# Attention A: the output tail of a query block is deferred into the head loop of the next block

## The chip, the cores and the metric

The kernel runs on one Trainium2 chip, on all 8 of its cores. Each core does two of the 16 sequences by itself; the cores exchange nothing. The time is that of the slowest core, in microseconds (us) on the device.

## The reference

Two layers of a streaming encoder, then a final norm. Each layer has two groups of attention heads side by side; the change lies in group A. Shapes: 16 sequences of 2048 frames, model width 1024, A has 8 heads of 64, chunks of 64 frames.

```python
for i in range(DEPTH):                       # 2 layers
    xn = rmsnorm(h, norm_mix[i])
    z = xn @ w_in[i]                         # q_a, k_a, v_a, gate_a, and the inputs of group B
    # A: each 64-frame chunk attends to itself and the 8 chunks before it
    s = einsum(q_chunk, k_band) * 64 ** -0.5 + rel_bias[clipped distance]
    o_a = softmax(s) @ v_band
    o_b = mla_attention(...)                 # B: latent attention, block-causal
    mixed = concat([o_a * silu(gate_a), o_b * silu(gate_b)])
    h = h + mixed @ w_out[i]
    h = h + (p[i] @ w_pe[i]) * sigmoid(rmsnorm(h, norm_ple[i]) @ w_pg[i] + b_pg[i])
return rmsnorm(h, norm_final)
```

## The kernel before

A core works through its two sequences (s) and, in each, through two layers (l). A layer has four stages with a barrier of all engines between them: projections, attention A, attention B, and the output with the per-layer input. So attention A runs four times; each run is called a pass here.

In a pass the keys (kT) and values (vres) of the sequence are loaded into SBUF, and the loop `for pr in range(NT)` (L666) goes over 16 blocks of 128 queries. Block pr sees the key blocks pr-4 to pr, five of them from pr = 4 on; blocks 0 to 3 see one to four. A block has 8 heads (hh). For each head:

- `scores(hh, hh % 3)` (L675) multiplies keys and queries on TensorE, one matmul of 128 columns for each key block, into one of three pairs of PSUM banks: 0 and 1, 2 and 3, 4 and 5 (`SC`, L663).
- `softmax_pv` (L685) has ScalarE take the exponential out of that pair into one of four buffers PT, VectorE multiply 384 of the 640 columns by the exponential of the bias (Et), and TensorE multiply PT by the values, which carry a column of ones for the sum. The result of heads 0 to 3 lies in bank 6, that of heads 4 to 7 in bank 7.

The list `pend` keeps two heads between `scores` and `softmax_pv`. So the order on TensorE is scores 0, scores 1, scores 2, PV 0, scores 3, PV 1, and so on to scores 7, PV 5, PV 6, PV 7.

Behind the last head stands the tail (L721 to L731): for each of the two banks a reciprocal of the four sums (rcp) and a multiply into `on` on VectorE; then one VectorE instruction that multiplies `on` by half the gate `sgt` into `mx`; four transposes of `mx` on TensorE into bank 5; and a ScalarE copy from there into `mixTa`. Bank 5 belongs to the third pair of the scores.

Each engine runs its instructions in the order in which the program writes them. Waits come from `Region` objects: a reader waits for the last writer of a region, and a writer for the last writer and all readers since. `PR[i]` is the region of PSUM bank i.

At the head of a block SyncE's queue gets three loads for it (L670 to L672): the queries into qtA and qtB, the gates into sgt. Each has two buffers, so a load waits for the reads of the block two before.

Of the kernel before, what the change touches and what calls it, by code (L numbers as in the profile page):

```python
# [7 lines left out]
BF16 = mybir.dt.bfloat16  # L8
I32 = mybir.dt.int32
AF = mybir.ActivationFunctionType  # L10
# [145 lines left out]
def build_program(taps=()):  # L156
# [67 lines left out]
    def SB(stack, name, shape, dt):  # L224
        sbn[0] += 1
        return stack.enter_context(nc.sbuf_tensor(f"sb{sbn[0]}_{name}", shape, dt))
# [40 lines left out]
    with top:  # L267
# [86 lines left out]
        for s in range(2):  # L354
# [59 lines left out]
            for l in range(2):  # L414
# [213 lines left out]
                with contextlib.ExitStack() as ph23:  # L628
# [3 lines left out]
                    with contextlib.ExitStack() as ph:  # L632
# [9 lines left out]
                        PT = [SB(ph, f"PT{i}", [128, 640], BF16) for i in range(4)]  # L642
                        PT_r = [Region(f"PT{i}") for i in range(4)]
                        rcp = SB(ph, "rcp", [128, 8], F32)
                        rcp_r = Region("rcp")
                        on = SB(ph, "on", [128, 512], F32)
                        on_r = Region("on")
                        mx = SB(ph, "mx", [128, 512], BF16)
                        mx_r = Region("mx")
                        def load_slab(t):  # L650
                            sl = slice(t * SL, (t + 1) * SL)
                            dma(kT[:, :, sl], kTa_d[:, t, :, :], [kTa_r[c][t] for c in range(4)], [kAB_r[t]], f"d_kAB{t}")
# [10 lines left out]
                        SC = [0, 2, 4]  # L663
                        slotcol = {1: 0, 2: 128, 0: 256, 3: 384, 4: 512}
                        ptrot = Rot(range(4))
                        for pr in range(NT):  # L666
                            qb_ = pr % 2
                            qsrc = [qTa_r[c][pr // 4] for c in range(4)]
# [16 lines left out]
                            def softmax_pv(hh, sci):  # L685
                                b0 = SC[sci]
                                pi = ptrot.next()
                                cols = sorted(slotcol[b] for b in blocks)
                                runs = []
                                for cc in cols:  # L690
                                    if runs and runs[-1][1] == cc:
                                        runs[-1][1] = cc + 128
                                    else:
                                        runs.append([cc, cc + 128])
                                for (c0, c1) in runs:
                                    ACT(PT[pi][:, c0:c1], PSA[:, b0 * 512 + c0:b0 * 512 + c1], AF.Exp, [PR[b0], PR[b0 + 1]],
                                        [PT_r[pi]], scale=SCALE_A)
                                if 0 in blocks:
                                    w0, e0 = 256, 0
                                elif 3 in blocks:  # L700
                                    w0, e0 = 384, 128
                                else:
                                    w0, e0 = 512, 256
                                TT(PT[pi][:, w0:640], PT[pi][:, w0:640], Et[:, hh, e0:384], ALU.mult, [PT_r[pi], E_r], [PT_r[pi]])
                                ob = 6 + hh // 4
                                oc = (hh % 4) * 65
                                for bi, b in enumerate(blocks):
                                    j = pr - 4 + b
                                    col = slotcol[b]
                                    mm(PS[ob][:, oc:oc + 65], PT[pi][:, col:col + 128], vres[:, j, hh * 65:(hh + 1) * 65],  # L710
                                       bi == 0, bi == len(blocks) - 1, [PT_r[pi], vres_r[j // 4]], [PR[ob]], bi == len(blocks) - 1)

                            pend = []
                            for hh in range(8):
                                scores(hh, hh % 3)
                                pend.append((hh, hh % 3))
                                if len(pend) > 2:
                                    softmax_pv(*pend.pop(0))
                            while pend:
                                softmax_pv(*pend.pop(0))  # L720
                            for g in range(2):  # L721
                                ov = PS[6 + g][:, 0:260].rearrange("p (h d) -> p h d", d=65)
                                RECIP(rcp[:, g * 4:(g + 1) * 4], ov[:, :, 64], [PR[6 + g]], [rcp_r])
                                TT(on[:, g * 256:(g + 1) * 256].rearrange("p (h d) -> p h d", d=64), ov[:, :, 0:64],
                                   bc_last(rcp[:, g * 4:(g + 1) * 4], 64), ALU.mult, [PR[6 + g], rcp_r], [on_r])
                            STT(mx[:, :], on[:, :], 0.5, sgt[qb_][:, :], ALU.mult, ALU.mult, [on_r, sgt_r[qb_]], [mx_r])
                            for c in range(4):
                                tr(PSB[5][:, c * 128:(c + 1) * 128], mx[:, c * 128:(c + 1) * 128], ident_b[:], [mx_r, const_r],
                                   [PR[5]], c == 3)
                            ACT(mixTa[:, :, pr * 128:(pr + 1) * 128], PSB[5][:, 0:512].rearrange("p (c t) -> p c t", t=128),  # L730
                                AF.Copy, [PR[5]], [mixT_r[pr]])  # L731
                        if "dbg_mixa" in dbg and s == 0 and l == 0:
                            dma(dbg["dbg_mixa"], mixTa[:, :, :], mixT_r, [Region("d")], "d_dbg")
                        S.barrier()
# [291 lines left out]
```

How the kernel before makes its waits and increments, by code:

```python
                def body(h, ops=ops):  # L133
                    for fn, waits, incd in ops:
                        for (k, v) in waits:
                            h.wait_ge(sems[k], v)
                        if fn is None:
                            continue
                        ins = fn(h)
                        if incd is not None:
                            ins.then_inc(sems[incd[0]], incd[1])
```

## Time and profile before

| | |
|---|---|
| time of the kernel, median of 2 runs | 3667.2 us (3649.0 and 3685.39) |
| time of the profiled execution | 3644.9 us |
| span of the profile, slowest core | 3643.4 us (cores from 3614.6 to 3643.4) |
| TensorE matmuls busy | 2517.4 us, 69% of the span |
| VectorE busy | 1607.3 us, 44% |
| ScalarE busy | 1325.1 us, 36% |
| mean granted clock of TensorE, slowest core | 0.811 |

The profile is of one execution, on the slowest of its cores; the busy times and the rows further down are of that core. Busy shares are means over stages that differ. In the rows PE is TensorE, PEld its weight loads, DVE is VectorE, ACT is ScalarE, SPq the queue of SyncE. L258 and the like are the lines of helpers that all instructions of a kind share, so the tile names tell the places apart: PE with sb_qtA or sb_qtB are scores, PE with sb_vres is PV, PE with sb_mx are the transposes. The granted clock is a share of TensorE's 2.4 GHz.

### The profile page before, as it was taken

How to read it: one execution, taken by the hardware profiler on the slowest of the kernel's cores; microseconds unless marked ns; L12 is line 12 of the kernel's file. 1: busy time of each engine (PE TensorE's matmuls, PEld its weight loads, DVE VectorE, ACT ScalarE, POOL GpSimd, SP SyncE). 2: the span in 40 equal slices, each digit the busy share in tenths (PEclk: the TensorE clock that was granted, in tenths of full speed). 3: DMA queues.
4: the chain of work that ended last, by engine and by line, in shares of the span. 5: the costliest groups of instructions: out<-in, count | busy, mean ns of one | idle time of the engine just before them, and what ended most of it. 6: DMA issues, size and time to landing. Idle time of an engine off the chain costs nothing.

```text
span 3643.4 us, 52121 instructions; the slowest of 8 cores (3614.6 to 3643.4 us)
## 1 busy us (share of the span) xinstructions
PE 2517.4 (69%) x16960; PEld 1465.5 (40%) x16960; DVE 1607.3 (44%) x3113; ACT 1325.1 (36%) x2109; POOL 205.3 (6%) x569
## 2 busy tenths in 40 slices
PE   0397656488788656589725967466896967566896
PEld 0343336354343335354314433353543433453544
DVE  2434444215734444216664345342266345342275
ACT  1212235363413235363413122454533122454533
POOL 0100000100110000100002000001002000001000
PEclk9998766699888777699855978667997978567997
DMA  1564131502164131502036521205103521215102
GB/s 35 149 103 83 57 96 27 128 16 35 29 102 89 51 102 27 128 16 36 24 119 143 112 69 61 81 24 137 30 7 61 113 68 64 77 26 135 30 7 99
DMA packets 261638, 254.44 MB, mean 70 GB/s; under 512 B 94464, under 2 KB 233728, under 8 KB 259584
## 3 DMA queue, kind: packets, MB, share of 16 engines
q1 hardware_dynamic: 175488, 198.68, 17.4%
q0 software_dynamic: 85888, 52.44, 11.5%
q8 instruction: 144, 2.36, 0.3%
q14 instruction: 118, 0.97, 0.1%
HBM read 208.90 MB, written 94.57 MB: 83 GB/s over the span
## 4 chain that ended last, share of the span: by engine, by line
PE 55%; DVE 16%; ACT 9%; issue 7%; DMA 6%; SPq 4%; POOL 1%; DVEq 1%; ACTq 0%; POOLq 0%
PE psa L258 53%; SPq L255 4%; ACT sb_PT L229 4%; PE psa L262 3%; DMA sb_xs<-x 2%; ACT sb_sq L229 2%; DVE sb_on L232 2%; DMA y<-sb_yst 1%; DVE sb_PT L232 1%; DVE sb_mx L242 1%; DVE sb_f32a L232 1%; DMA sb_qn<-qb 1%; DMA sb_qtB<-qTa 1%; DVE sb_u L242 1%; DVE sb_onb L232 1%
## 5 line engine op out<-in xcount | busy, mean ns | idle before, releaser
L258 PE MATMUL psa<-sb_hbf,sb_wg 128*128 128x512 bf16 x1664 | 388.5, 398 | 22.6 <-ACT sb_vbaug L229 18.5
L229 ACT ACTIVATE sb_PTb<-psa 128x512 bf16<-128x512 f32 (+3 forms) x640 | 308.6, 531 | 216.2 <-PE psa L258 208.3
L229 ACT ACTIVATE sb_PT<-psa 128x640 bf16<-128x640 f32 (+2 forms) x576 | 312.7, 585 | 133.3 <-PE psa L258 114.7
L232 DVE TENSOR_TENSOR sb_PT<-sb_PT,sb_Et 128x384 bf16<-128x384 bf16 (+2 forms) x512 | 171.5, 337 | 378.9 <-ACT sb_PT L229 378.2
L258 PE MATMUL psa<-sb_wg,sb_hbf 128*128 128x512 bf16 x1536 | 334.5, 380 | 0.0
L258 PE MATMUL psa<-sb_qn,sb_kn 128*128 128x512 bf16 (+3 forms) x640 | 233.2, 372 | 105.8 <-DMA sb_qn<-qb 105.8
L258 PEld LDWEIGHTS psa<-sb_hbf,sb_wg 128*128 128x128 bf16 x1664 | 168.6, 102 | 238.6 <-issue 60.8
L258 PE MATMUL psa<-sb_vres,sb_PT 128*128 128x65 bf16 x2240 | 188.1, 221 | 85.4 <-DVE sb_PT L232 65.5
L258 PE MATMUL psa<-sb_hb,sb_wpg 128*128 128x512 bf16 x1024 | 247.0, 385 | 0.0
L249 DVE RECIPROCAL sb_rcpb<-psa 128x2 f32<-128x2 f32 x128 | 21.5, 168 | 487.2 <-PE psa L258 429.0
L258 PE MATMUL psa<-sb_qn,sb_krT 128*128 128x512 bf16 (+3 forms) x640 | 231.8, 370 | 0.0
L258 PE MATMUL psa<-sb_qtA,sb_kT 128*128 128x128 bf16 x1120 | 161.8, 300 | 91.6 <-DMA sb_qtB<-qTa 87.9
L258 PEld LDWEIGHTS psa<-sb_wg,sb_hbf 128*128 128x128 bf16 x1536 | 150.3, 98 | 182.2 <-issue 2.6
L258 PE MATMUL psa<-sb_dg,sb_ones_f 128*128 128x128 f32 x512 | 141.1, 424 | 107.4 <-DVE sb_dg L236 77.9
L258 PE MATMUL psa<-sb_vbres,sb_PTb 128*128 128x129 bf16 x2176 | 197.4, 223 | 23.7 <-DVE sb_onb L232 17.1
L262 PE MATMUL psa<-sb_ident_f,sb_xs 128*128 128x128 f32 x256 | 60.5, 418 | 215.7 <-DMA sb_xs<-x 215.7
L258 PEld LDWEIGHTS psa<-sb_vbres,sb_PTb 128*128 128x128 bf16 x2176 | 152.8, 99 | 101.5 <-issue 42.5
L258 PEld LDWEIGHTS psa<-sb_vres,sb_PT 128*128 128x128 bf16 x2240 | 136.5, 115 | 137.3 <-issue 132.1
L236 DVE TENSOR_SCALAR sb_f32a<-psa,sb_rcol 128x512 f32<-128x512 f32 x128 | 96.1, 750 | 163.6 <-PE psa L258 160.2
L258 PEld LDWEIGHTS psa<-sb_dg,sb_ones_f 128*128 128x128 f32 x512 | 109.1, 292 | 138.0 <-issue 137.9
L258 PE MATMUL psa<-sb_qtB,sb_kT 128*128 128x128 bf16 x1120 | 153.8, 288 | 0.0
L258 PEld LDWEIGHTS psa<-sb_qtA,sb_kT 128*128 128x128 bf16 x1120 | 112.8, 138 | 97.9 <-issue 97.4
(129 smaller groups left out, 3631.4 us busy)
## 6 DMA issues: line engine op xcount, KB each, us to landing
sb_wg<-w_in POOLq DMA_DIRECT2D x20, 1024.0 KB, 11.8
sb_xs<-x SPq DMA_DIRECT2D x32, 512.0 KB, 3.6
y<-sb_yst SPq DMA_DIRECT2D x32, 512.0 KB, 2.6
qb<-sb_ost SPq DMA_DIRECT2D x96, 128.0 KB, 1.7
va<-sb_vaug SPq DMA_DIRECT2D x64, 130.0 KB, 1.9
sb_vres<-va SPq DMA_DIRECT2D x16, 520.0 KB, 9.1
vb<-sb_vbaug SPq DMA_DIRECT2D x64, 129.0 KB, 2.3
sb_vbres<-vb SPq DMA_DIRECT2D x16, 516.0 KB, 12.3
```

Of the source, the lines that this page charges most:

```text
L229: S.op("act", lambda h: h.activation(out=out, in_=in_, func=func, **kw), reads=reads, writes=writes)
L232: S.op(eng, lambda h: h.tensor_tensor(out=out, in0=in0, in1=in1, op=op), reads=reads, writes=writes)
L236: S.op(eng, lambda h: h.tensor_scalar(out=out, in0=in0, scalar1=s1, scalar2=None, op0=op0), reads=reads, writes=writes)
L242: S.op(eng, lambda h: h.scalar_tensor_tensor(out=out, in0=in0, scalar=scalar, in1=in1, op0=op0, op1=op1), reads=reads, writes=writes)
L249: S.op("dve", lambda h: h.reciprocal(out=out, in_=in_), reads=reads, writes=writes)
L255: S.op(eng, lambda h: h.dma_start(out=out, in_=in_), reads=reads, writes=writes, dma_key=key)
L258: S.op("pe", lambda h: h.matmul(out, lhsT=lhsT, rhs=rhs, start=start, stop=stop, skip_group_check=skip), reads=reads, writes=writes, inc=last)
L262: S.op("pe", lambda h: h.transpose(out, in_, ident), reads=reads, writes=writes, inc=last)
```

## The change

The tail is split, and most of it is put later in the program.

- The reciprocal and multiply of a bank become a function `norm_half(g)`. Its first half, `norm_half(0)`, is written right behind the PV of head 3 of the same block.
- The rest, `norm_half(1)`, the gate multiply, the four transposes and the copy, becomes a function `tail` that is kept and called in the next block, in the head loop at hh = 4: behind the scores of head 4 and the `softmax_pv` of head 2, ahead of the scores of head 5. The last block's tail is called behind the loop.
- `mx` gets a second buffer, and the regions of `rcp` and `on` are split in two halves.

```diff
--- before.py
+++ after.py
@@ -642,11 +642,11 @@
                         PT = [SB(ph, f"PT{i}", [128, 640], BF16) for i in range(4)]
                         PT_r = [Region(f"PT{i}") for i in range(4)]
                         rcp = SB(ph, "rcp", [128, 8], F32)
-                        rcp_r = Region("rcp")
+                        rcp_r = [Region("rcp0"), Region("rcp1")]
                         on = SB(ph, "on", [128, 512], F32)
-                        on_r = Region("on")
-                        mx = SB(ph, "mx", [128, 512], BF16)
-                        mx_r = Region("mx")
+                        on_r = [Region("on0"), Region("on1")]
+                        mx = [SB(ph, f"mx{i}", [128, 512], BF16) for i in range(2)]
+                        mx_r = [Region(f"mx{i}") for i in range(2)]
                         def load_slab(t):
                             sl = slice(t * SL, (t + 1) * SL)
                             dma(kT[:, :, sl], kTa_d[:, t, :, :], [kTa_r[c][t] for c in range(4)], [kAB_r[t]], f"d_kAB{t}")
@@ -663,6 +663,7 @@
                         SC = [0, 2, 4]
                         slotcol = {1: 0, 2: 128, 0: 256, 3: 384, 4: 512}
                         ptrot = Rot(range(4))
+                        deferred_tail = None
                         for pr in range(NT):
                             qb_ = pr % 2
                             qsrc = [qTa_r[c][pr // 4] for c in range(4)]
@@ -710,25 +711,43 @@
                                     mm(PS[ob][:, oc:oc + 65], PT[pi][:, col:col + 128], vres[:, j, hh * 65:(hh + 1) * 65],
                                        bi == 0, bi == len(blocks) - 1, [PT_r[pi], vres_r[j // 4]], [PR[ob]], bi == len(blocks) - 1)
 
+                            def norm_half(g):
+                                ov = PS[6 + g][:, 0:260].rearrange("p (h d) -> p h d", d=65)
+                                RECIP(rcp[:, g * 4:(g + 1) * 4], ov[:, :, 64], [PR[6 + g]], [rcp_r[g]])
+                                TT(on[:, g * 256:(g + 1) * 256].rearrange("p (h d) -> p h d", d=64), ov[:, :, 0:64],
+                                   bc_last(rcp[:, g * 4:(g + 1) * 4], 64), ALU.mult, [PR[6 + g], rcp_r[g]], [on_r[g]])
+
                             pend = []
+
+                            def issue_pv():
+                                hh, sci = pend.pop(0)
+                                softmax_pv(hh, sci)
+                                if hh == 3:
+                                    norm_half(0)
+
                             for hh in range(8):
                                 scores(hh, hh % 3)
                                 pend.append((hh, hh % 3))
                                 if len(pend) > 2:
-                                    softmax_pv(*pend.pop(0))
+                                    issue_pv()
+                                if hh == 4 and deferred_tail is not None:
+                                    deferred_tail()
+                                    deferred_tail = None
                             while pend:
-                                softmax_pv(*pend.pop(0))
-                            for g in range(2):
-                                ov = PS[6 + g][:, 0:260].rearrange("p (h d) -> p h d", d=65)
-                                RECIP(rcp[:, g * 4:(g + 1) * 4], ov[:, :, 64], [PR[6 + g]], [rcp_r])
-                                TT(on[:, g * 256:(g + 1) * 256].rearrange("p (h d) -> p h d", d=64), ov[:, :, 0:64],
-                                   bc_last(rcp[:, g * 4:(g + 1) * 4], 64), ALU.mult, [PR[6 + g], rcp_r], [on_r])
-                            STT(mx[:, :], on[:, :], 0.5, sgt[qb_][:, :], ALU.mult, ALU.mult, [on_r, sgt_r[qb_]], [mx_r])
-                            for c in range(4):
-                                tr(PSB[5][:, c * 128:(c + 1) * 128], mx[:, c * 128:(c + 1) * 128], ident_b[:], [mx_r, const_r],
-                                   [PR[5]], c == 3)
-                            ACT(mixTa[:, :, pr * 128:(pr + 1) * 128], PSB[5][:, 0:512].rearrange("p (c t) -> p c t", t=128),
-                                AF.Copy, [PR[5]], [mixT_r[pr]])
+                                issue_pv()
+
+                            def tail(pr=pr, qb_=qb_, mxi=pr % 2):
+                                norm_half(1)
+                                STT(mx[mxi][:, :], on[:, :], 0.5, sgt[qb_][:, :], ALU.mult, ALU.mult, [on_r[0], on_r[1], sgt_r[qb_]],
+                                    [mx_r[mxi]])
+                                for c in range(4):
+                                    tr(PSB[5][:, c * 128:(c + 1) * 128], mx[mxi][:, c * 128:(c + 1) * 128], ident_b[:],
+                                       [mx_r[mxi], const_r], [PR[5]], c == 3)
+                                ACT(mixTa[:, :, pr * 128:(pr + 1) * 128], PSB[5][:, 0:512].rearrange("p (c t) -> p c t", t=128),
+                                    AF.Copy, [PR[5]], [mixT_r[pr]])
+                            deferred_tail = tail
+                        if deferred_tail is not None:
+                            deferred_tail()
                         if "dbg_mixa" in dbg and s == 0 and l == 0:
                             dma(dbg["dbg_mixa"], mixTa[:, :, :], mixT_r, [Region("d")], "d_dbg")
                         S.barrier()
```

## Rows read from the trace of the kernel before

**Rows 1.** Tile view of `mx`: who waited for it, us in all, and how often.
```profile
  PE psa L262: 128.8, 64
```

**Rows 2.** Timeline of ACT: `mixTa` copies of blocks 3 and 15, passes three and four.
```profile
2335.18 0.60 ACT L229 ACTIVATE sb_mixTa<-psa 128x512 bf16<-128x512 bf16 x1 [3.52 <-PE psa L262]
...
2455.98 0.60 ACT L229 ACTIVATE sb_mixTa<-psa 128x512 bf16<-128x512 bf16 x1 [3.59 <-PE psa L262]
...
3151.86 0.60 ACT L229 ACTIVATE sb_mixTa<-psa 128x512 bf16<-128x512 bf16 x1 [3.89 <-PE psa L262]
...
3275.05 0.60 ACT L229 ACTIVATE sb_mixTa<-psa 128x512 bf16<-128x512 bf16 x1 [3.59 <-PE psa L262]
```

**Rows 3.** Timeline of PE, blocks 10 and 11 of pass four: start, duration, operation, count.
```profile
3222.92 0.59 PE L262 MATMUL psa<-sb_ident_b,sb_mx 128*128 128x128 bf16 x4 [1.99 <-DVE sb_mx L242]
...
3225.45 0.44 PE L258 MATMUL psa<-sb_vres,sb_PT 128*128 128x65 bf16 x5 [0.34 <-DVE sb_PT L232]
...
3225.69 0.72 PE L258 MATMUL psa<-sb_qtB,sb_kT 128*128 128x128 bf16 x5
...
3228.93 0.53 PE L258 MATMUL psa<-sb_qtB,sb_kT 128*128 128x128 bf16 x5
...
3230.86 0.32 PE L258 MATMUL psa<-sb_vres,sb_PT 128*128 128x65 bf16 x5 [0.30 <-DVE sb_rcp L249]
...
3233.16 0.58 PE L262 MATMUL psa<-sb_ident_b,sb_mx 128*128 128x128 bf16 x4 [1.99 <-DVE sb_mx L242]
...
3233.54 0.74 PE L258 MATMUL psa<-sb_qtA,sb_kT 128*128 128x128 bf16 x5
```

**Rows 4.** Timeline of DVE in the same stretch.
```profile
3224.94 0.36 DVE L232 TENSOR_TENSOR sb_PT<-sb_PT,sb_Et 128x384 bf16<-128x384 bf16 x1 [2.17 <-ACT sb_PT L229]
...
3226.13 0.36 DVE L232 TENSOR_TENSOR sb_PT<-sb_PT,sb_Et 128x384 bf16<-128x384 bf16 x1 [0.24 <-ACT sb_PT L229]
...
3230.36 0.36 DVE L232 TENSOR_TENSOR sb_PT<-sb_PT,sb_Et 128x384 bf16<-128x384 bf16 x1 [0.26 <-ACT sb_PT L229]
...
3230.63 0.17 DVE L249 RECIPROCAL sb_rcp<-psa 128x4 f32<-128x4 f32 x1
...
3230.91 0.42 DVE L232 TENSOR_TENSOR sb_on<-psa,sb_rcp 128x256 f32<-128x256 f32 x1
...
3231.73 0.42 DVE L232 TENSOR_TENSOR sb_on<-psa,sb_rcp 128x256 f32<-128x256 f32 x1
...
3232.33 0.69 DVE L242 SCALAR_TENSOR_TENSOR sb_mx<-sb_on,sb_sgt 128x512 bf16<-128x512 f32 x1 [0.17 <-DVE sb_on L232]
```

**Rows 5.** Timeline of ACT in the same stretch.
```profile
3223.60 0.60 ACT L229 ACTIVATE sb_mixTa<-psa 128x512 bf16<-128x512 bf16 x1 [3.59 <-PE psa L262]
...
3224.14 1.90 ACT L229 ACTIVATE sb_PT<-psa 128x640 bf16<-128x640 f32 x3
...
3226.51 3.74 ACT L229 ACTIVATE sb_PT<-psa 128x640 bf16<-128x640 f32 x5 [0.48 <-PE psa L258]
```

**Rows 6.** Timelines of PE, then DVE, early in attention B.
```profile
696.26 0.95 PE L258 MATMUL psa<-sb_vbres,sb_PTb 128*128 128x129 bf16 x6
...
697.22 0.17 DVE L249 RECIPROCAL sb_rcpb<-psa 128x2 f32<-128x2 f32 x1 [0.65 <-PE psa L258]
```

**Rows 7.** Timeline of all engines, block 1 of pass one into block 2.
```profile
515.63 0.29 DVE L232 TENSOR_TENSOR sb_PT<-sb_PT,sb_Et 128x256 bf16<-128x256 bf16 x1 [0.15 <-ACT sb_PT L229]
...
518.70 0.47 PE L258 MATMUL psa<-sb_vres,sb_PT 128*128 128x65 bf16 x4 [0.86 <-DVE sb_PT L232]
...
521.59 0.52 PE L258 MATMUL psa<-sb_qtA,sb_kT 128*128 128x128 bf16 x3
```

**Rows 8.** Timeline of SyncE's queue, `sgt` load at the end of block 11.
```profile
3233.09 0.33 SPq L255 DMA_DIRECT2D sb_sgt<-sga  x1
```

**Rows 9.** Half-microsecond windows, block 11: busy us by engine, granted clock, DMA share, GB/s.
```profile
3222.90:3223.40 0.50, 0.48 (x5) 0.50 (x6) 0.00 (x0) 0.00 (x0) 0.00 (x0) 0.50 0.00 0
...
3230.90:3231.40 0.50, 0.28 (x5) 0.15 (x5) 0.42 (x1) 0.00 (x0) 0.00 (x0) 1.00 0.44 101
```

## Prediction

> **What bounds the kernel now.** I read the tile view of the mix buffer first, because the change is about what happens around it. It says that TensorE (PE) sat idle 128.8 us in 64 waits for `mx` [rows 1], 2.01 us each: once for every query block of attention A (16 blocks, in four passes: two sequences by two layers). That is the largest sum a change here can remove, 3.5% of the span. Next come the ScalarE (ACT) copies into `mixTa`, one per block, whose spacing is the period of the block: twelve blocks take 123.19 us in one pass and 120.80 us in another, so 10.27 and 10.07 us, in the mean 10.17 [rows 2]. Last I put the timelines of three engines beside each other over one full block, blocks 10 and 11 of the fourth pass [rows 3 to 5], and read the start-to-start distance of every step that waits for the one before. No engine is full there: ACT, say, works 0.60 + 1.90 + 3.74 = 6.24 us of 10.24 [rows 5]. The block is a set of hand-overs. Its end is PV7 (PE 3230.86), the normalisation on VectorE (DVE), `mx` at 3232.33, the transposes at 3233.16, and then the next block's scores at 3233.54: the wait to be removed lies between PV7 and the transposes.
>
> I call scores and PV of head h "sc" and "pv", the ACT exponential "exp", the DVE bias multiply "mul".
>
> **What is removed.** Before, the next sc0 starts 3233.54 - 3230.86 = 2.68 us after pv7 [rows 3]. After, nothing stands between them on PE, and its banks (0, 1) were read by exp6, long done. It then follows pv7 as sc3 follows pv0, 3225.69 - 3225.45 = 0.24 [rows 3]. Gain at the block boundary: 2.44 us. From sc0 to pv0 the chain is the same as before, as the copy hid under sc0 to exp0.
>
> **What is added, in the middle of the next block.** Every queue is served in the order written, and the tail now stands in three of them: on DVE after mul2, on PE after pv2 and ahead of sc5 and pv3, on ACT after exp2 and ahead of exp3. The other half of the normalisation stands on DVE after mul3 and ahead of mul4, and it needs pv3. So I follow the hand-overs from the start of mul2 (zero) to pv7, each with a distance of before:
> - mul2 to reciprocal 0.27, reciprocal to normalising multiply 0.28, that to `mx` 0.60, `mx` to transposes 0.83 [rows 3, 4]: 1.98
> - transposes to copy, 3223.60 - 3222.92 = 0.68; copy to the next exp 0.54; exp to mul 0.80 [rows 3 to 5]: exp3 at 3.20, mul3 at 4.00
> - mul to pv 0.51 (3224.94 to 3225.45) [rows 3, 4]: pv3 at 4.51. sc5 ahead of it waits for the copy, since bank 5 is half of its pair, and is done before that
> - pv3 to reciprocal: attention A shows no such wait undisturbed by DVE. In attention B a reciprocal starts 0.01 after the PV's end (696.26 + 0.95, then 697.22) [rows 6], and pv0 took 0.44 [rows 3]. I take 0.44: 4.95
> - reciprocal to multiply 0.28; then mul4, which depends on neither: between 0.34 (0.42 long, with the overlap of 0.08 by which a reciprocal enters before mul7 ends) and 0.60 (the dependent `mx` write after it) [rows 4]. It is nearer to the independent pair, so 0.37: mul4 at 5.60
> - mul4 to pv4 0.51, pv4 to sc7 0.24, sc to exp 3226.51 - 3225.69 = 0.82, exp to mul 0.80, mul to pv7 0.51 [rows 3 to 5]: pv7 at 8.48.
>
> exp4 to exp6, mul5, mul6, pv5 and pv6 fit beside this chain. Before, the same stretch is 3230.86 - 3226.13 = 4.73 [rows 3, 4]. Loss 3.75 against a gain of 2.44: a full block gets 1.31 us longer than the 10.24 of this one, 11.55 in all, and 1.38 over the mean period. The reason in one sentence: at the boundary the tail stood in the open once; in its new place the same latency stands in the open again, with the copy and a second round trip behind it, as three queues hold the next heads behind it.
>
> **The sum.** 48 full blocks (12 in each pass) by 1.38: 66 us. Blocks 1 to 3 of a pass have fewer key blocks. In block 1 the stretch from mul2 (515.63) to pv7 (the last two of four matmuls from 518.70, so 518.82) is 3.2 [rows 7], and with its own shorter score and exp steps my chain is about 7.0: 3.8 lost. The boundary gives 521.59 - 518.82 - 0.15 = 2.6 [rows 7], and some 0.2 more where sc2 or exp0 waited for the copy. Net 1.0, estimated from these rows; by 12 such blocks, 12 us. Block 0 has no tail before it, but has the round trip pv3 to mul4, 1.1 us by the same distances; it has back 0.2 at its end: 4 times 0.9, 4 us. The tail of the last block stays where it was. Sum: +82 us. Of the clock, which I come to, I take 5 back: +77.
>
> **Edits that I cost at nothing.** Two `mx` buffers, split regions: no instruction more, since 64 blocks have the same number of operations as before. On the queue of SyncE the load of `sgt` waits for the `mx` write, and moves with it: before it was issued at 3233.09, 0.07 after that write [rows 8]. After, it is issued in mid-block, still ahead of the q loads of the block after the next, which wait for sc7 anyway; it is read more than a block later. Were it late, `mx` would wait, with PE and ACT queued behind.
>
> **TensorE's clock.** In the block shown the granted clock is 0.50 (1.2 GHz) in the first half microsecond and in the eleven behind it, while PE is busy almost without a break; it is at 1.00 (2.4 GHz) at the end of the block, where PE mostly waits [rows 9]. After the change the work of a block is cut by waits of about 1 us, so I expect the low level nearly throughout, which is the level of the distances used. Were it high throughout, six steps of the chain would shrink: sc 0.72 to 0.53 (twice), pv 0.44 to 0.32 (three times) [rows 3], the transposes by some 0.2: about 0.95 a block, 46 us in 48 blocks. At a tenth of that: the 5 us above.
>
> **The base.** The profiled execution took 3644.9 us (span 3643.4 and 1.5 around it); the two timed runs were 3649.0 and 3685.4, median 3667.2. The span's sum gives 3722, the median 3744; I take the middle between the two bases, 3658, and say 3735. About 2% is what a measurement of this kernel can tell from no change, and 73 us is 2%: my sum lies just beyond.
>
> **The rivals.**
> (a) *The wait is simply hidden.* If PE has other work at hand while the tail runs, the 128.8 us of rows 1 go and nothing comes in their place: 3658 - 129 = 3529. For it: sc3 and sc4 need nothing of the tail, and only sc5 wants the bank of the copy. Against it: the transposes can go 1.98 us after mul2, while pv2, the last thing ahead of them, starts at 0.51 and is over at 0.95. It decides only if sc5, exp3 and mul4 don't queue behind the tail, which the written order says they do. The Trainium skill (Perfetto Trace Analysis, Optimization Strategy) says that consistent bubbles can mean too few buffers for the next tile; by that rule a second `mx` would free the bubble and this rival would hold. The rows speak against it: what ends the bubble is `mx` itself, not a free buffer. Chance 0.06.
> (b) *Only the tail's own chain costs.* If the early half of the normalisation falls into time in which DVE would wait for exp4 anyway, the heads from pv3 on run at the pace of before, 0.81 us a head (sc3 to sc7, 3.24 by four) [rows 3]: pv4 at 5.32, sc7 at 5.60, pv7 1.93 after it (3228.93 to 3230.86) at 7.53 and not 8.48. The block then grows by 0.43 over the mean, 21 us in 48, and the small blocks by nothing: 3679. Against it: mul4 could start 0.6 after mul3 (mul0 to mul2 is 1.19 for two) [rows 4], and in that time pv3 has barely begun. Chance 0.08.
> (c) *The clock stays high.* Then 82 - 46 = +36: 3694. For it: three of the waits are shorter than the one that is removed. Against it: rows 9 show the high level only after an unbroken run of matmuls, and the new waits break it. Chance 0.12.
> (d) *The forecast*, 3735: chance 0.74. Its bounds: mul4 at 0.60 instead of 0.37 adds 11 us; with 0.34 and a quarter of the clock's gain it is +69. With the two bases 3645 and 3667: 3714 to 3760.
>
> **How the numbers follow.** The range takes in (d) with its bounds, the slower of the two timed runs as a base (3685 + 82 = 3767), (c), and (b) at its own value: 3675 to 3775; (a) and what lies beside all four is left out. Slower by over 2%: somewhat over two thirds of (d), 0.51. Within 2%: the rest of (d), with (b) and (c), 0.43. Faster: (a), 0.06.
>
> **What the changed profile would show.** PE's wait for `mx` is still there, now between pv2 and the transposes, about 1.0 us instead of 2.0. exp3 starts 0.54 after the copy and not 0.6 after exp2: ACT idles some 2 us there. DVE's reciprocal waits for pv3, and mul4 starts 0.3 to 0.6 after the normalising multiply; pv4 follows pv3 by about 1.6 us (0.8 before). sc0 follows pv7 by 0.24. The copies stand 11.3 to 11.6 us apart in full blocks; other stages don't move. I am wrong if the copies stand under 10.3 apart, which would mean that one of the three queues is not held as I say, or if the clock rows read 1.00 through the middle of the block.

## The result and the profile after

| | before | after |
|---|---|---|
| time, median | 3660.32 us (10 runs) | 3734.96 us (11 runs) |
| ratio, undisturbed runs, 95% interval | 1 | 1.0196 (1.0157 to 1.0234) |
| span of the profiled execution | 3643.4 us | 3732.7 us |
| the four attention A passes, from the first exponential to the start of the last copy, sum | 623.4 us | 703.9 us |

The change makes the kernel slower by 2.0%; whether by more than 2% the interval leaves open. 80.5 us of the 89.3 us between the two profiled spans lie in attention A (pass four, for one, was 3117.72 to 3275.05 and is 3185.41 to 3361.53; the other three are added in the same way). The two profiles are of different cores (6 before, 4 after), and the cores of one run differ by up to 29 us before and 38 after, more than the rest; in the mean of the eight cores attention A grows by 81.2 us and all else by 4.7. Medians, here and below, take in executions in which part of the chip ran at a lower granted clock, while ratios leave these out: the others average 3656.9 us before and 3728.6 after.

The tile view of `mx` in the changed kernel, the row that answers to [rows 1]:

```profile
  PE psa L262: 56.7, 64
```

TensorE now waits 56.7 us for `mx` and not 128.8: 0.89 us a block. The removed wait is more than half gone, and the kernel is slower. The ScalarE timeline, copies of blocks 3 and 14 in pass four (against [rows 2]; a copy now runs in the block after its own):

```profile
3226.71 0.60 ACT L229 ACTIVATE sb_mixTa<-psa 128x512 bf16<-128x512 bf16 x1 [2.57 <-PE psa L262]
...
3352.62 0.60 ACT L229 ACTIVATE sb_mixTa<-psa 128x512 bf16<-128x512 bf16 x1 [2.77 <-PE psa L262]
```

Eleven blocks in 125.91 us: 11.45 us each, where it was 10.27. Where they go is seen on three engines over one full block. PE:

```profile
3281.95 0.48 PE L258 MATMUL psa<-sb_vres,sb_PT 128*128 128x65 bf16 x5
...
3283.06 0.58 PE L262 MATMUL psa<-sb_ident_b,sb_mx 128*128 128x128 bf16 x4 [0.63 <-DVE sb_mx L242]
...
3284.48 0.69 PE L258 MATMUL psa<-sb_qtB,sb_kT 128*128 128x128 bf16 x5 [0.84 <-ACT sb_mixTa L229]
...
3285.54 0.43 PE L258 MATMUL psa<-sb_vres,sb_PT 128*128 128x65 bf16 x5 [0.37 <-DVE sb_PT L232]
...
3287.20 0.43 PE L258 MATMUL psa<-sb_vres,sb_PT 128*128 128x65 bf16 x5 [0.70 <-DVE sb_PT L232]
...
3289.58 0.44 PE L258 MATMUL psa<-sb_vres,sb_PT 128*128 128x65 bf16 x5 [0.85 <-DVE sb_PT L232]
...
3289.82 0.72 PE L258 MATMUL psa<-sb_qtA,sb_kT 128*128 128x128 bf16 x5
```

In order: pv2, the transposes, sc5, pv3, pv4, pv7, then sc0 of the next block. sc0 follows pv7 by 0.24 us, the boundary is closed as the change wants (2.68 in [rows 3]). But there is a pause ahead of the transposes (0.63), of sc5 (0.84), of pv3 (0.37), of pv4 (0.70) and of pv7 (0.85). DVE in the same stretch:

```profile
3281.07 0.36 DVE L232 TENSOR_TENSOR sb_PT<-sb_PT,sb_Et 128x384 bf16<-128x384 bf16 x1 [0.24 <-ACT sb_PT L229]
...
3281.34 0.17 DVE L249 RECIPROCAL sb_rcp<-psa 128x4 f32<-128x4 f32 x1
...
3282.22 0.69 DVE L242 SCALAR_TENSOR_TENSOR sb_mx<-sb_on,sb_sgt 128x512 bf16<-128x512 f32 x1 [0.17 <-DVE sb_on L232]
...
3285.03 0.36 DVE L232 TENSOR_TENSOR sb_PT<-sb_PT,sb_Et 128x384 bf16<-128x384 bf16 x1 [2.12 <-ACT sb_PT L229]
...
3286.08 0.18 DVE L249 RECIPROCAL sb_rcp<-psa 128x4 f32<-128x4 f32 x1 [0.69 <-PE psa L258]
...
3286.37 0.42 DVE L232 TENSOR_TENSOR sb_on<-psa,sb_rcp 128x256 f32<-128x256 f32 x1
...
3286.71 1.06 DVE L232 TENSOR_TENSOR sb_PT<-sb_PT,sb_Et 128x384 bf16<-128x384 bf16 x3
...
3289.07 0.36 DVE L232 TENSOR_TENSOR sb_PT<-sb_PT,sb_Et 128x384 bf16<-128x384 bf16 x1 [1.30 <-ACT sb_PT L229]
```

mul2, the tail's reciprocal and mix write (0.17 us behind its last input on VectorE, so it did not wait for the load of `sgt`), then nothing for 2.12 us until mul3; then 0.69 us of waiting for pv3 ahead of the reciprocal, and mul4 to mul6 in one piece behind it, though exp4 had ended a microsecond before. ACT:

```profile
3283.74 0.60 ACT L229 ACTIVATE sb_mixTa<-psa 128x512 bf16<-128x512 bf16 x1 [2.77 <-PE psa L262]
...
3284.23 1.89 ACT L229 ACTIVATE sb_PT<-psa 128x640 bf16<-128x640 f32 x3
...
3288.26 0.70 ACT L229 ACTIVATE sb_PT<-psa 128x640 bf16<-128x640 f32 x1 [0.96 <-PE psa L258]
```

The copy waited 2.77 us for the transposes, and exp3 stands right behind it, 0.49 us later; before, exp3 ran 0.48 us after the end of exp2 [rows 5]. From mul2 (3281.07) to pv7 (3289.58) it is 8.51 us; before it was 4.73.

### The profile page after: what moved, and what is told of

Same layout as the page of the kernel before. It is cut to its first block, busy times and chain, and to the rows that moved or that the text cites. A ratio compares the mean times of both kernels' runs of the same rounds, so it can differ in the third digit from the quotient of the medians.

```text
span 3732.7 us, 51745 instructions; the slowest of 8 cores (3695.0 to 3732.7 us)
## 1 busy us (share of the span) xinstructions
PE 2516.0 (67%) x16768; PEld 1472.7 (39%) x16960; DVE 1595.4 (43%) x3113; ACT 1318.9 (35%) x2109; POOL 205.2 (5%) x569
## 4 chain that ended last, share of the span: by engine, by line
PE 53%; DVE 16%; ACT 10%; issue 9%; DMA 6%; SPq 5%; POOL 1%; DVEq 1%; ACTq 0%; POOLq 0%
PE psa L258 51%; SPq L255 4%; ACT sb_PT L229 4%; PE psa L262 3%; DVE sb_PT L232 2%; DMA sb_xs<-x 2%; ACT sb_sq L229 2%; DMA y<-sb_yst 1%; DVE sb_mx L242 1%; DVE sb_f32a L232 1%; DMA sb_qtB<-qTa 1%; DMA sb_qn<-qb 1%; ACT sb_mixTa L229 1%; DVE sb_u L242 1%; DVE sb_hT L242 1%
## 5 line engine op out<-in xcount | busy, mean ns | idle before, releaser
L258 PE MATMUL psa<-sb_vres,sb_PT 128*128 128x65 bf16 x2240 | 197.0, 238 | 166.2 <-DVE sb_PT L232 166.2
L258 PEld LDWEIGHTS psa<-sb_vres,sb_PT 128*128 128x128 bf16 x2240 | 151.0, 126 | 220.3 <-issue 220.0
L258 PE MATMUL psa<-sb_qn,sb_kn 128*128 128x512 bf16 (+3 forms) x588 | 207.5, 362 | 0.0
L232 DVE TENSOR_TENSOR sb_ost<-psa,sb_rbc 128x512 bf16<-128x512 f32 x128 | 88.5, 691 | 144.2 <-PE psa L258 143.2
```

What stands on the lines that cost most here:

```text
L232: S.op(eng, lambda h: h.tensor_tensor(out=out, in0=in0, in1=in1, op=op), reads=reads, writes=writes)
L258: S.op("pe", lambda h: h.matmul(out, lhsT=lhsT, rhs=rhs, start=start, stop=stop, skip_group_check=skip), reads=reads, writes=writes, inc=last)
```

## The experiments

Every kernel below is the changed one with the edit shown; its A time is the sum of the four passes, measured as in the table above (623.4 before, 703.9 after). In the executions profiled here the other seven cores lie within 7 us of the A time given, in the kernel with the mix at the end of its block within 13. Block means are from copy to copy, blocks 3 to 14 of the four passes (10.15 before, 11.45 after). Three explanations compete: the queue theory of the prediction (two chains of hand-overs stand in the open, because other heads are queued behind them), a bank theory (the scores of head 5 wait for bank 5), and a clock theory (PE pauses, so its clock is lower).

**The early half, put back.** `norm_half(0)` moves to the end of the block.

```diff
                                 softmax_pv(hh, sci)
-                                if hh == 3:
-                                    norm_half(0)
...
                             while pend:
                                 issue_pv()
+                            norm_half(0)
```

> The changed kernel, but the first half of the normalisation (reciprocal and multiply of heads 0 to 3) stands at the end of the block instead of behind the PV of head 3. Queue theory (the cost is two round trips that stand in the open, the tail's in ScalarE's and TensorE's queues and the early half's in VectorE's): the second one is gone, so mul4 follows mul3 by 0.6 us, pv4 follows pv3 by about 0.8 instead of 1.65, and a full block takes about 10.6 us instead of 11.45; time about 3690, ratio to the kernel before about 1.008. Bank theory (the cost is that sc5 waits for the copy to leave bank 5): nothing changes, 3735, ratio 1.02. Clock theory (the lower granted clock is what costs): blocks shorten only if the clock rises, and then in PE's own steps.

Measured: ratio 1.006 (1.0041 to 1.008), median 3668.43, A time 640.4. The timeline of DVE and PE shows mul3, pv3, mul4, pv4:

```profile
609.77 0.36 DVE L232 TENSOR_TENSOR sb_PT<-sb_PT,sb_Et 128x384 bf16<-128x384 bf16 x1 [1.92 <-ACT sb_PT L229]
...
610.27 0.44 PE L258 MATMUL psa<-sb_vres,sb_PT 128*128 128x65 bf16 x5 [0.62 <-DVE sb_PT L232]
...
610.37 0.36 DVE L232 TENSOR_TENSOR sb_PT<-sb_PT,sb_Et 128x384 bf16<-128x384 bf16 x1 [0.24 <-ACT sb_PT L229]
...
611.04 0.48 PE L258 MATMUL psa<-sb_vres,sb_PT 128*128 128x65 bf16 x5
```

mul4 comes 0.60 us after mul3 and pv4 0.77 after pv3, against 1.68 and 1.66 in the changed kernel. Without this half 63.4 of the 80.5 us in A are gone. Neither the bank nor the position of the tail was touched, so the bank theory can't be all of it. The blocks took 10.4 us in the mean, where I had forecast 10.6, and the median lies 22 us under the forecast.

**The early half alone.** The tail stays at the end of its own block.

```diff
-                            deferred_tail = tail
+                            tail()
```

> The first half of the normalisation stands behind the PV of head 3, as in the changed kernel, but the tail stays at the end of its own block, as before. Queue theory: the round trip pv3, reciprocal, multiply, mul4 alone costs 0.8 to 0.95 us a full block and nothing is gained at the end, since the second reciprocal waits for pv7 either way: blocks of about 11.0 us, time about 3700, ratio about 1.012. Bank and clock theories: no cost, ratio 1.00, or slightly faster, since the end of the block has one VectorE pair less.

Measured: ratio 1.013 (1.0066 to 1.0195), median 3698.91, A time 660.6, so 37.2 us over before. The direction and the ratio are the forecast ones, but the blocks took 10.7 us and not 11.0. The timeline shows pv3, the reciprocal that waits for it, and pv4:

```profile
655.45 0.31 PE L258 MATMUL psa<-sb_vres,sb_PT 128*128 128x65 bf16 x5
...
655.87 0.18 DVE L249 RECIPROCAL sb_rcp<-psa 128x4 f32<-128x4 f32 x1 [0.56 <-PE psa L258]
...
656.99 0.31 PE L258 MATMUL psa<-sb_vres,sb_PT 128*128 128x65 bf16 x5 [0.95 <-DVE sb_PT L232]
```

pv3 to pv4 is 1.54 us here, not 1.66, and both took 0.31: in this order the stretch partly ran at the high clock. So the same edit costs 37 us beside the old tail and 63 us beside the new one; the parts of the change don't simply add up (where the difference lies comes further down).

**The half behind head 5.** The same early half, two heads later.

```diff
-                                if hh == 3:
+                                if hh == 5:
                                     norm_half(0)
```

> The changed kernel with the first half of the normalisation behind the PV of head 5 instead of head 3. It is still early, but pv3 was over two heads before, so it finds its data ready. Queue theory: what costs is the wait and not the place in the block: the same time as with that half at the end of the block, 3668 within 12, ratio 1.006 within 0.004. If the VectorE work itself were what the loop has no room for (0.45 + 0.17 us ahead of mul6), the time would stay near 3735.

Measured: ratio 1.0049 (1.0032 to 1.0066), median 3669.29, A time 646.1. DVE's timeline shows mul5, the reciprocal, the multiply and mul6:

```profile
604.28 0.36 DVE L232 TENSOR_TENSOR sb_PT<-sb_PT,sb_Et 128x384 bf16<-128x384 bf16 x1 [0.24 <-ACT sb_PT L229]
...
604.55 0.18 DVE L249 RECIPROCAL sb_rcp<-psa 128x4 f32<-128x4 f32 x1
...
604.84 0.42 DVE L232 TENSOR_TENSOR sb_on<-psa,sb_rcp 128x256 f32<-128x256 f32 x1
...
605.29 0.36 DVE L232 TENSOR_TENSOR sb_PT<-sb_PT,sb_Et 128x384 bf16<-128x384 bf16 x1
```

The reciprocal starts 0.27 us after mul5, with no wait. mul6 is 1.01 us after mul5, 0.2 more than the pace of the heads, and the time is that of the run with the half at the end. The work on VectorE costs next to nothing (A time 646.1 against 640.4); what cost was the wait for a PV that had just been queued.

**A bank of its own.** The transposes and the copy use bank 7.

```diff
-                                    tr(PSB[5][:, c * 128:(c + 1) * 128], ... [PR[5]], c == 3)
-                                ACT(mixTa[...], PSB[5][:, 0:512]..., AF.Copy, [PR[5]], [mixT_r[pr]])
+                                    tr(PSB[7][:, c * 128:(c + 1) * 128], ... [PR[7]], c == 3)
+                                ACT(mixTa[...], PSB[7][:, 0:512]..., AF.Copy, [PR[7]], [mixT_r[pr]])
```

> The changed kernel with the four transposes in bank 7, which no score uses and which is free at that moment, instead of bank 5. Bank theory: sc5 goes 1.1 us earlier, pv3 with it, so a full block loses at least 0.6 us: 3705 or less. Queue theory: sc5 does go earlier, but exp3 still stands behind the copy in ScalarE's queue, so pv3 is as late as before: blocks of 11.3 to 11.6 us, time 3735 within 8, ratio 1.02.

Measured: ratio 1.0229 (1.0176 to 1.0281), median 3725.56, A time 703.1: no difference from the changed kernel. The timeline shows the transposes, sc5, the exponentials from exp3 on, and pv3:

```profile
609.56 0.38 PE L262 MATMUL psa<-sb_ident_b,sb_mx 128*128 128x128 bf16 x4 [0.88 <-DVE sb_mx L242]
...
609.78 0.44 PE L258 MATMUL psa<-sb_qtB,sb_kT 128*128 128x128 bf16 x5
...
610.54 1.89 ACT L229 ACTIVATE sb_PT<-psa 128x640 bf16<-128x640 f32 x3
...
611.84 0.43 PE L258 MATMUL psa<-sb_vres,sb_PT 128*128 128x65 bf16 x5 [1.62 <-DVE sb_PT L232]
```

sc5 goes 0.22 us after the transposes began instead of 1.42; the wait for the bank is gone. pv3 still comes 2.28 us after the transposes, against 2.48, because exp3 stands behind the copy; the 0.2 us are the transposes themselves, which took 0.38 here and 0.58 there.

**exp3 ahead of the copy.** The exponential of head 3 is issued on ScalarE before the tail's copy; bank 5 stays. (`before_copy` issues that exponential; the lines that split `softmax_pv` for it are left out.)

```diff
+                                if before_copy is not None:
+                                    before_copy()
                                 ACT(mixTa[...], PSB[5][:, 0:512]..., AF.Copy, [PR[5]], [mixT_r[pr]])
```

> The changed kernel, but the exponential of head 3 stands ahead of the tail's copy in ScalarE's queue; the transposes are still in bank 5. Queue theory: exp3 runs at once and mul3 follows the mix write; then sc5, which waits for the copy, ends last ahead of pv3: pv3 at 3.9 us after mul2 instead of 4.5, blocks shorter by 0.6 us, time about 3703, ratio about 1.011. Bank theory: sc5 is what holds the block, and it is not earlier: no change, 3735.

Measured: ratio 1.0158 (1.0087 to 1.0229), median 3695.62, A time 658.1. The interval overlaps that of the changed kernel, so the ratio alone decides nothing; the A times of the eight cores do, with 658 to 663 here and 703 to 704 there. The timeline shows exp3, the copy, sc5, pv3:

```profile
601.56 0.70 ACT L229 ACTIVATE sb_PT<-psa 128x640 bf16<-128x640 f32 x1 [0.48 <-PE psa L258]
...
603.65 0.60 ACT L229 ACTIVATE sb_mixTa<-psa 128x512 bf16<-128x512 bf16 x1 [1.39 <-PE psa L262]
...
604.39 0.44 PE L258 MATMUL psa<-sb_qtB,sb_kT 128*128 128x128 bf16 x5 [0.84 <-ACT sb_mixTa L229]
...
604.67 0.31 PE L258 MATMUL psa<-sb_vres,sb_PT 128*128 128x65 bf16 x5
```

exp3 runs 2.09 us before the copy. pv3 now comes only after sc5, which waits 0.74 us from the copy's start. What the bank theory named ends last here, after the first hold is lifted.

**Both holds lifted.** The two edits together.

```diff
-                                       [mx_r[mxi], const_r], [PR[5]], c == 3)
-                                ACT(mixTa[...], PSB[5][:, 0:512]..., AF.Copy, [PR[5]], [mixT_r[pr]])
+                                       [mx_r[mxi], const_r], [PR[7]], c == 3)
+                                if before_copy is not None:
+                                    before_copy()
+                                ACT(mixTa[...], PSB[7][:, 0:512]..., AF.Copy, [PR[7]], [mixT_r[pr]])
```

> The changed kernel with both holds lifted: the transposes in bank 7 and the exponential of head 3 ahead of the copy. Queue theory: each alone gave nothing or 0.6 us a block because the other came last; together pv3 follows the transposes and sc5 at once, 2.9 us after mul2 instead of 4.5: blocks of 9.7 to 9.9 us, time about 3655, ratio 1.00. The early half's round trip on VectorE is still there. If the two were independent, the gains of the two single runs would add up to 40 us, 3695.

Measured: ratio 0.9992 (0.9965 to 1.0019), median 3653.29, A time 619.3. The timeline shows the transposes, sc5 and pv3:

```profile
609.27 0.59 PE L262 MATMUL psa<-sb_ident_b,sb_mx 128*128 128x128 bf16 x4 [0.63 <-DVE sb_mx L242]
...
609.64 0.74 PE L258 MATMUL psa<-sb_qtB,sb_kT 128*128 128x128 bf16 x5
...
610.18 0.48 PE L258 MATMUL psa<-sb_vres,sb_PT 128*128 128x65 bf16 x5
```

pv3 comes 0.91 us after the transposes. In A the bank alone gave 0.7 us, exp3 alone 45.8, both 84.6: two holds in parallel, of which the longer counted. The time is the forecast one, but most full blocks took 10.17 us, not 9.7 to 9.9. The 84.6 here and the 63.4 of the early half come to more than the 80.5 that the change lost, which is possible since it also gains at the boundary: 2.44 us a block, some 117 in 48 blocks.

**The mix at the end of its block.** All VectorE work of the tail stands behind pv7 of its own block; only the transposes (bank 5) and the copy are deferred to hh = 4.

```diff
                             while pend:
                                 issue_pv()
+                            norm_half(0)
+                            norm_half(1)
+                            mxi = pr % 2
+                            STT(mx[mxi][:, :], on[:, :], 0.5, sgt[qb_][:, :], ...)
...
-                            def tail(pr=pr, qb_=qb_, mxi=pr % 2):
-                                norm_half(1)
-                                STT(mx[mxi][:, :], on[:, :], 0.5, sgt[qb_][:, :], ...)
+                            def tail(pr=pr, mxi=mxi):
```

> All VectorE work of the tail (both halves and the mix write) stands at the end of its own block; only the four transposes (bank 5) and the copy are called in the next block, where the changed kernel calls its tail. Queue theory: the mix is ready about 2.2 us after pv7, long before pv2, so the transposes go at once and the copy holds exp3 for about 1.5 us instead of 3.9 in all; pv7 comes 6.4 us after mul2 (8.5 in the changed kernel, 4.7 before) and the boundary's 2.4 us are kept but for some 0.15 us by which mul0 waits for the mix write: blocks of about 9.5 us, time about 3618, ratio 0.99. Bank theory: sc5 still waits for the copy out of bank 5, so at least half of the loss stays: 3690 or more.

Measured: ratio 0.9878 (0.9798 to 0.9959), A time 600.6. The ratio is the forecast one, but most full blocks took 10.1 us and not 9.5, so the agreement is in part luck: A is 103 us shorter than in the changed kernel, where the forecast had 117. The timeline shows mul2, pv2 and the transposes:

```profile
609.35 0.36 DVE L232 TENSOR_TENSOR sb_PT<-sb_PT,sb_Et 128x384 bf16<-128x384 bf16 x1 [0.24 <-ACT sb_PT L229]
...
610.39 0.48 PE L258 MATMUL psa<-sb_vres,sb_PT 128*128 128x65 bf16 x5
...
610.68 0.61 PE L262 MATMUL psa<-sb_ident_b,sb_mx 128*128 128x128 bf16 x4
```

pv2 comes 1.04 us after mul2 and not 0.51: PE was still at sc3, pv1 and sc4, which stand ahead of it. I had taken the hand-over where PE's own work ends last.

**Only ready work in each queue.** As the last one, but the transposes (`deferred_tail`) go behind pv0 into bank 7, and the copy (`deferred_copy`) behind exp2. The edit is shown against the last one, without the bank.

```diff
+                                if hh == 2 and deferred_tail is not None:
+                                    deferred_tail()
                                 if hh == 4 and deferred_tail is not None:
-                                    deferred_tail()
+                                    deferred_copy()
```

> VectorE's work of the tail at the end of its own block; the transposes behind pv0 of the next block, into bank 7; the copy on ScalarE behind exp2. Queue theory: nothing in any queue stands ahead of work that is ready, except the transposes themselves: they take PE 0.4 us that it has, and the copy falls into the 0.5 us in which ScalarE waits for sc3. Blocks of about 8.4 us instead of 10.2, time about 3550, ratio 0.97. Clock theory: with fewer pauses on PE the clock may stay high for longer, and the blocks be shorter than 8.0.

Measured: ratio 0.9591 (0.9509 to 0.9673), median 3512.13, A time 485.9. This beats the kernel before by 4.1%. PE's timeline shows pv0, the transposes behind it, and pv0 of the next block:

```profile
598.20 0.44 PE L258 MATMUL psa<-sb_vres,sb_PT 128*128 128x65 bf16 x5 [1.26 <-DVE sb_PT L232]
...
598.44 0.62 PE L262 MATMUL psa<-sb_ident_b,sb_mx 128*128 128x128 bf16 x4
...
606.22 0.31 PE L258 MATMUL psa<-sb_vres,sb_PT 128*128 128x65 bf16 x5 [1.26 <-DVE sb_PT L232]
```

The ScalarE timeline of the same stretch:

```profile
599.16 0.60 ACT L229 ACTIVATE sb_mixTa<-psa 128x512 bf16<-128x512 bf16 x1 [0.79 <-PE psa L262]
...
599.69 3.51 ACT L229 ACTIVATE sb_PT<-psa 128x640 bf16<-128x640 f32 x5
```

This block takes 8.02 us, and most others of the pass 7.4 to 7.9, where I had forecast 8.4. The transposes start 0.24 after pv0 without a wait; the copy stands in a gap of ScalarE, with five exponentials behind it in one piece. That blocks are shorter than forecast goes with the clock. The next row (window; busy us of PE, PEld, DVE, ACT, POOL with counts; granted clock; DMA share; GB/s) is one block of pass two, from copy to copy, at 1.00 throughout: 7.43 us. Blocks at a mean of 0.77 to 0.78 took 7.9, and the four passes have 0.78 to 0.83, where the kernel before has 0.63 to 0.67.

```profile
1360.79:1368.22 7.43, 4.62 (x88) 3.85 (x86) 4.45 (x13) 5.58 (x9) 0.00 (x0) 1.00 0.14 37
```

**The transposes one head later.** They stand behind pv1, the copy still behind exp2. The edit is against the last one.

```diff
-                                if hh == 2 and deferred_tail is not None:
+                                if hh == 3 and deferred_tail is not None:
                                     deferred_tail()
```

> The same as the kernel with the transposes behind pv0, but with the transposes one head later, behind pv1; the copy still behind exp2. Queue theory: the mix is ready either way; the copy now waits for later transposes and exp3 behind it by some 0.4 us: blocks of 8.4 to 8.8 us, time 3550 to 3570, ratio about 0.972.

Measured: ratio 0.9702 (0.962 to 0.9784), inside the forecast, and 1.1% behind the one above. The two intervals overlap, the times behind them don't (3548.8 and 3556.7 us; 3505.2 to 3516.5 above): the later transposes cost some 40 us, where I had expected at most 20. Where these go is not shown.

**Filler.** Matmuls that nothing reads go into PE's pauses around the transposes: six ahead, eight behind, into bank 4 (`fill(n)` issues n of them).

```diff
+                                if fill is not None:
+                                    fill(6)
                                 for c in range(4):
                                     tr(PSB[5]...)
                                 ACT(mixTa...)
+                                if fill is not None:
+                                    fill(8)
```

> The changed kernel with matmuls added that nothing reads (into bank 4, before sc5 overwrites it): six ahead of the transposes and eight behind them, as much as fits into PE's waits for the mix and for the copy at the low clock (0.64 and 0.85 us). No wait is moved. Clock theory (the block is longer because PE pauses and the clock falls): PE is now busy from pv0 to sc5, the clock rises, and the block comes back to 10.2 us, the time to about 3660. Queue theory: the hand-overs of VectorE and ScalarE stay; if the clock rises behind the filler, PE's own steps on the chain give back at most 0.8 us a block, so 10.7 to 11.5 us, time 3700 to 3735, still slower than before.

Measured: ratio 1.0147 (1.011 to 1.0184), A time 678.0. The same window of this kernel and, in the second fence, of the changed one:

```profile
560.00:660.00 100.00, 65.66 (x902) 56.72 (x900) 40.26 (x119) 51.90 (x82) 0.00 (x0) 0.79 0.10 25
```

```profile
560.00:660.00 100.00, 63.85 (x731) 54.34 (x729) 39.39 (x115) 50.24 (x80) 0.00 (x0) 0.60 0.09 24
```

The granted clock rises from 0.60 to 0.79 and gives back 25.9 us of the 80.5 in A. (The intervals of the ratios, 1.0147 and 1.0196, overlap; the A times of the eight cores are 675 to 682 here and 703 to 704 there.) So the clock has a share, but the order stays slower than before at a higher clock than before had.

Single blocks tell more, since some run at one level throughout. These windows go from copy to copy: the changed kernel, both holds lifted, and the mix at the end of its block, all at 0.50; the filler kernel and again the mix at the end, at 1.00; and a block of the kernel before.

```profile
3306.56:3318.12 11.56, 7.84 (x84) 6.63 (x84) 4.50 (x13) 5.69 (x9) 0.00 (x0) 0.50 0.09 24
```

```profile
1398.63:1408.80 10.17, 7.53 (x87) 6.79 (x85) 4.50 (x13) 5.69 (x9) 0.00 (x0) 0.50 0.10 26
```

```profile
601.30:611.39 10.09, 7.68 (x84) 6.71 (x84) 4.60 (x13) 5.70 (x9) 0.00 (x0) 0.50 0.11 28
```

```profile
2386.15:2396.64 10.49, 5.72 (x102) 4.62 (x100) 4.41 (x13) 5.69 (x9) 0.00 (x0) 1.00 0.11 27
```

```profile
630.84:639.14 8.30, 4.79 (x84) 3.88 (x84) 4.46 (x13) 5.59 (x10) 0.00 (x0) 1.00 0.12 32
```

```profile
3264.83:3275.05 10.22, 6.91 (x84) 5.91 (x81) 4.68 (x13) 5.84 (x9) 0.00 (x0) 0.67 0.00 0
```

At the same low level the changed kernel needs 11.56 us where lifting both holds leaves 10.17 and the mix at the end 10.09: that difference is the order of the work and no clock. And in the changed order a block at 1.00 throughout still takes longer (10.49) than one of the kernel before at 0.67 (10.22). So the clock theory fails as the main cause.

## Why the prediction was right

The forecast was 3735 us, the measured median is 3734.96. The agreement to the last digit is luck: two bases lay 22 us apart, their middle is 3656 and not 3658 as I wrote, and the median takes in more than the ratio does. The sum itself was +77; attention A grew by 80.5, and the averages that the ratio compares lie 72 apart. That the change costs more than 2%, to which I gave 0.51, is not decided.

- *What is removed.* 0.24 us from pv7 to sc0 forecast and measured, so 2.44 a block.
- *The chain in the middle.* Forecast 8.48 from mul2 to pv7, measured 8.51. Its links were mostly as read from before: 0.27, 0.28, 0.60, 0.84 to the transposes, 0.68 to the copy. Two were off in opposite directions: exp3 follows the copy by 0.49, not 0.54, and the reciprocal follows pv3 by 0.54, not 0.44 (in this block; I had taken from attention B that a reciprocal starts 0.01 after the end of the PV, and here it was 0.11). mul4 follows the multiply by 0.34, the lower end of its bounds, and not 0.37. Two runs show that the chain is the one that counts: without the early half mul4 and pv4 move up with it, and with a bank of its own sc5 moves up and pv3, which waits for exp3, does not.
- *Full blocks* forecast at 11.55, measured at 11.45 in the mean; blocks of 11.25, 11.37 and 11.57 us alternate. 48 times the 1.30 over the mean of before is 62 us of the 80.5 (forecast 66); the smaller blocks and the ends make up the other 18 (forecast 16).
- *The clock.* I expected the low level nearly throughout and took a tenth of the full effect. Over 560 to 660 us the mean is 0.60, so a fifth of the time is high; over the four passes it is 0.56 to 0.57, about a seventh. The level falls differently on blocks with the same instructions: some of 11.57 us are at 0.50 throughout, and those of 11.25 have a mean of 0.70. Four filler blocks at 0.70 take 11.25 as well, so it is the clock that the filler changes, and not the order. The filler block at 1.00 is 1.07 us shorter than that of the changed kernel at 0.50, or 51 us in 48; I had 0.95 and 46.
- *One reading was wrong, at no cost to the sum.* I had pv2 over 0.95 after mul2 and so a wait of 1.0 us for `mx`. pv2 started 0.88 after mul2, since PE was behind with sc4, and the pause is 0.63 us here; over the full blocks it is 0.62 to 1.17. The transposes still went 1.99 after mul2. In the run with the mix at the end of its block the same slip did cost: 10.1 us a block against 9.5.

The rivals. (a), that the wait is hidden, failed because the transposes and what follows stand in the queues ahead of work that was ready. The buffer rule that I set beside it (the Trainium skill, Perfetto Trace Analysis, Optimization Strategy) doesn't explain this bubble: the second `mx` buffer is there, and PE still waits 56.7 us for `mx`. The same section of the Trainium skill also advises to make the dependencies that block an engine start sooner, which the fastest kernel does: its `mx` write stands behind its own block's PV, and no longer behind mul2 of the next. (b), that the early half hides, is refuted by the run that puts it back: 63.4 us in A. (c), that the clock stays high, held for about a seventh of the time.

Why the early half costs 63 us beside the deferred tail but 37 beside the old one can be read from the traces, here in the mean over blocks 5 to 14 of the four passes. With it, pv3 to pv4 is about as long in both, 1.65 and 1.61 us. Beside the deferred tail this distance is 0.66 without the early half, and nothing comes back behind it: pv4 to pv7 stays at 2.4 and pv7 to sc0 at 0.25. Beside the old tail it is 0.81, and 0.27 comes back: pv4 to pv7 falls from 2.15 to 2.05, and pv7 to sc0 from 2.68 to 2.51, as one VectorE pair less stands ahead of the last reciprocal. That is 1.03 us more a block in the one case and 0.52 in the other. Left open is how much of these lengths is the clock, which differs between the kernels.

## What to carry to other kernels

A tail that is deferred into the next loop goes into every queue that it uses, and in each it holds the work behind it until its own data is ready. So put each step of a tail where its input is already there: the vector work right behind the last result, the transposes behind the first PV, the copy behind the exponential that is followed by a gap. And when two holds run in parallel, lifting one can show nothing (the bank alone, 0.7 us) or a part (exp3 alone, 45.8); only both together tell what they cost (84.6).

## What the runs showed of the hardware that I had not expected

The granted clock follows the order of the work strongly, with the same matmuls in each: the means over the four passes of attention A were 0.56 to 0.57 in the changed kernel, 0.63 to 0.67 before, and 0.78 to 0.83 in the fastest. A lower clock needn't mean a slower kernel: with the mix at the end of its block they were 0.52 to 0.56, and its A time (600.6) is below that of the kernel before (623.4). Matmuls that nothing reads raised the changed kernel's to 0.69 to 0.74 and took 25.9 us out of attention A.

What the level is worth depends on the order too: from 0.50 to 1.00 a block got 1.07 us shorter in the changed order (11.56, and 10.49 with filler), but 1.79 with the mix at the end (10.09 and 8.30). Blocks of one kernel, with identical instructions, alternate between a few lengths (11.25, 11.37, 11.57 us), as the high level falls on one part of the block or another.
